# An encoder layer on eight cores: the in-projection visits the other half's token blocks first, with its inputs laid out in longer runs

## The chip, the cores and the metric

The kernel runs as one program on the 8 cores of one Trainium2 chip. The metric is the device time of the slowest core, in microseconds (us). Each core computes its own outputs from its own inputs, and no core waits for another.

## The reference

One layer on x of shape (4, 4096, 1024):

```
z = rms_norm(x) @ w_in                     # columns: q 512 | k 128 | v 128 | xr 512 | xg 512
q, k = rms_norm per head (64 wide), then 2-D rotary; attention over all 4096 tokens, 8 query and 2 key heads
xc = depthwise conv of width 4 on xr, + bias
r, i = sigmoid(xc @ wa + ba), sigmoid(xc @ wx + bx)          # one set per direction, 64-wide blocks
a = exp(8 r log_sigmoid(lambda));  u = sqrt(1 - a^2) * i * xc
h = scan of (a, u) forwards + scan backwards, along the tokens
y = concat(rms_norm(attention), rms_norm(h * gelu(xg)))
x = x + y @ w_out;  x = x + relu(rms_norm(x) @ w_up)^2 @ w_down
x = x + sigmoid(rms_norm(x) @ w_ple_gate) * (p @ w_ple_proj);  return rms_norm(x)
```

## The kernel before, in words

Each of the four sequences is shared by two cores. A core owns 2048 tokens, for which it computes the output; for the other half's 2048 tokens it needs only k, v and xr (attention and the scans go over all tokens). For the second core of a pair the host reverses the tokens, so that a core's own half always comes first.

**Blocks.** The in-projection goes over 8 blocks of 512 tokens. `own(blk)` says whether a block is the core's own: blocks 0 to 3 are. A block consists of four tiles `t` of 128 tokens. For each tile `qkv(t)` computes q, k and v with the tokens on the partitions (8 matmuls of 512 and 8 of 256 columns for an own tile, 8 of 256 alone for one of the other half). `fm_group` computes 128 features of xr (j = 0 to 3) or xg (j = 4 to 7) for the 512 tokens, 8 matmuls of 512 columns: 8 groups in an own block, 4 in another. That makes 48 groups in all; `fm_before(blk)` counts those before a block. `ssq` sums the squares of x over its features, `logs` and `columns` turn the sum into the norm's factors, `cols` transposes it, and `qk_transpose` turns q and k.

**Engines.** Each engine works through a list written out by hand, and semaphores tie the lists together. ScalarE squares x (`squares`), converts the weights to bf16 with the norm's gain (`winq` for q, k, v; the xg half of `winf`), and does `part1` (squares of q and k, v out of PSUM, the heads' factors) and `part2` (the transposed q and k out of PSUM). VectorE does `part1` (sums per head), `part2` (factors and the cosine product of the rotary), `fm_out` (xr and xg out of PSUM, times the norm's factor), `tabs` (rotary tables times gains) and the xr half of `winf`. In an own tile GpSimd does the rest of the rotary (`rotate`), in a tile of the other half VectorE does. In the other half's blocks GpSimd squares half of x; in the own ones ScalarE squares all of it.

**Queues.** SyncE issues the weights and tables, GpSimd the x blocks, which it converts from f32 to bf16 on the way (three buffers: block b + 2 is issued when block b - 1 has been read by TensorE). x rows lie 4096 tokens long in memory, so that a block is read in runs of 2 kB; the weights are rows of 1792 columns, read in runs of 2 or 3 kB; the tables are read in runs of 256 bytes. After block 7's tiles GpSimd's list goes on with a load for the last projection and 20 DRAM-to-DRAM conversions `wbf` of the later weights (`L568`), and then with the casts `xcb` of the recurrence (`L578`).

**Behind it.** The recurrence: `conv` is a matmul with diagonal matrices `dg` (20 pairs of a high and a low part, 5 for each 128 features; ScalarE makes the low parts, VectorE the high ones, in `diagonals`), VectorE adds the bias (`xc`), GpSimd casts it, TensorE makes the gates, ScalarE their functions, VectorE the scans. `gelu` of xg stands on ScalarE ahead of the gates. The first conv waits for all 48 feature groups. Then come attention and, beside and behind it, the output projections and the MLP. Neither is touched by the change, except for the form of four loads of x into `H`.

## Time and profile before

| | |
|---|---|
| median of 3 runs | 1427.59 us (1427.20 to 1498.72) |
| profiled execution | 1426.44 us |
| its span on the slowest core (core 4) | 1424.9 us (all cores: 1418.9 to 1424.9) |
| TensorE / ScalarE / VectorE / GpSimd busy | 86% / 64% / 43% / 33% of the span |
| in-projection: span's start to the first conv | 217.9 us |
| recurrence: first conv to attention | about 173 us |
| attention, output projections, MLP | about 1034 us |

The times inside the program are counted from the span's start. "Idle before" is the time for which an engine stood still ahead of an instruction, with what ended it. A group "x8" is eight instructions that follow one another. The granted clock is 1.00 where TensorE runs at 2.4 GHz and 0.50 at 1.2 GHz.

### The profile page before, as it was taken

To read this page: it belongs to the slowest core of one execution; us is meant where nothing else is said; L and a number is where in the kernel's file an instruction comes from. 1 tells how busy PE (TensorE), PEld (TensorE's weight loads), DVE (VectorE), ACT (ScalarE), POOL (GpSimd) and SP (SyncE) were. 2 spreads that over 40 slices of the span, in tenths; PEclk is the share of its full clock that TensorE was granted. 3 is DMA by queue.
4 is the path that set the end of the run, shared out by engine and by line. 5 is a ranking of instruction groups with operands and counts; after the bars stand their busy time and mean duration, and the time that the engine had idled before them with its cause. 6 is when DMAs were issued, how large, how long until landed. Compare 5 with 4: busy or idle time off the path is not lost.

```text
span 1424.9 us, 35742 instructions; the slowest of 8 cores (1418.9 to 1424.9 us)
## 1 busy us (share of the span) xinstructions
PE 1228.1 (86%) x13643; PEld 520.5 (37%) x13688; DVE 613.5 (43%) x898; ACT 908.9 (64%) x1122; POOL 464.0 (33%) x461
## 2 busy tenths in 40 slices
PE   3799998657277768999998999999889999999995
PEld 1355553212022223344433344443334443444442
DVE  1578774888851212322215342221624321364216
ACT  4444567988999998656667766667677677230014
POOL 1445541111002203432213743221464321236314
PEclk9899999977589999999999999999999999999998
DMA  8722559999910060332221342522124242354431
GB/s 187 143 38 38 79 70 118 104 113 109 113 21 1 1 207 32 98 112 99 90 100 52 98 149 91 179 91 91 60 68 150 91 149 91 119 161 175 152 141 60
DMA packets 45235, 144.03 MB, mean 101 GB/s; under 512 B 13456, under 2 KB 22800, under 8 KB 34192
## 3 DMA queue, kind: packets, MB, share of 16 engines
q1 hardware_dynamic: 32480, 110.29, 22.8%
q0 software_dynamic: 12592, 31.46, 18.4%
q8 instruction: 115, 1.88, 0.5%
q14 instruction: 48, 0.39, 0.1%
HBM read 164.81 MB, written 29.36 MB: 136 GB/s over the span
## 4 chain that ended last, share of the span: by engine, by line
PE 69%; ACT 13%; issue 7%; DVE 7%; DMA 2%; POOL 1%; DVEq 0%; ACTq 0%; SPq 0%; POOLq 0%
PE ps L676 69%; ACT PT L999 7%; ACT lr L999 2%; ACT L1006 1%; ACT la L999 1%; DMA xT<-xT 1%; DMA tabS<-ropeS 1%; DVE HF L1477 1%; DVE gz L1298 1%; DVE xc L1295 0%; DVE gz L1292 0%; DVE li L1298 0%; DVE H L1298 0%; ACT li L999 0%; DVE fgh L1292 0%
## 5 line engine op out<-in xcount | busy, mean ns | idle before, releaser
L999 ACT ACTIVATE PT<-ps,misc 128x1024 bf16<-128x1024 f32 x512 | 537.2, 1121 | 190.7 <-PE ps L676 190.6
L676 PE MATMUL ps<-hb,ring 128*32 128x512 bf16 (+1 forms) x3646 | 230.0, 384 | 10.2 <-DVE gz L1292 9.5
L676 PE MATMUL ps<-AT,ring 128*32 128x512 bf16 (+1 forms) x3033 | 232.8, 379 | 0.5 <-issue 0.2
L676 PE MATMUL ps<-QT,KT 64*128 64x512 bf16 x1024 | 171.7, 390 | 68.7 <-ACT PT L999 63.2
L676 PE MATMUL ps<-PT,VX 128*32 128x512 bf16 x3072 | 217.7, 389 | 0.1
L483 POOL TENSOR_TENSOR AT<-rl 128x512 bf16<-128x512 f32 x128 | 137.8, 1078 | 182.3 <-DVE rl L1295 181.8
L1295 DVE TENSOR_SCALAR rl<-ps 128x512 f32<-128x512 f32 x128 | 88.1, 690 | 205.4 <-PE ps L676 202.1
L1292 DVE TENSOR_TENSOR gz<-ps,rr 128x512 f32<-128x512 f32 x64 | 44.2, 691 | 276.7 <-PE ps L676 274.6
L676 PEld LDWEIGHTS ps<-AT,ring 128*32 128x32 bf16 (+1 forms) x3040 | 106.3, 97 | 115.0 <-issue 1.5
L676 PEld LDWEIGHTS ps<-hb,ring 128*32 128x32 bf16 (+1 forms) x3648 | 103.6, 98 | 118.8 <-issue 20.8
L676 PEld LDWEIGHTS ps<-QT,KT 64*128 64x128 bf16 x1024 | 38.8, 94 | 201.0 <-issue 200.5
L676 PEld LDWEIGHTS ps<-PT,VX 128*32 128x32 bf16 x3072 | 60.9, 96 | 123.8 <-issue 95.2
L676 PE MATMUL ps<-xT,winf 128*128 128x512 bf16 x371 | 93.2, 394 | 11.7 <-DVE winf L1295 6.0
L483 POOL TENSOR_TENSOR sqn<-H 128x512 f32<-128x512 f32 x49 | 51.0, 1041 | 158.0 <-DVE H L1292 125.8
L676 PE MATMUL ps<-XR,dg 128*128 128x512 bf16 x316 | 80.9, 408 | 10.2 <-ACT la L999 9.7
L999 ACT ACTIVATE hbl<-H,prm 128x512 bf16<-128x512 f32 x16 | 11.3, 720 | 105.9 <-DVE H L1292 105.9
L483 POOL TENSOR_TENSOR ysq<-y 128x512 bf16<-128x512 f32 x16 | 17.5, 1096 | 173.0 <-DVE y L1292 173.0
L676 PE MATMUL ps<-hbl,ring 128*128 128x512 bf16 x313 | 70.0, 379 | 0.5
L676 PE MATMUL ps<-xcb,wbd 128*128 128x512 bf16 x92 | 30.7, 434 | 43.9 <-ACT la L999 23.5
L578 POOL CAST xcb<-xc 128x1024 bf16<-128x1024 f32 x16 | 25.4, 1586 | 120.4 <-DVE xc L1295 120.4
L676 PE MATMUL ps<-winq,xT 128*128 128x256 bf16 (+1 forms) x380 | 62.5, 314 | 0.3
L676 PEld LDWEIGHTS ps<-xT,winf 128*128 128x128 bf16 x384 | 37.5, 101 | 51.7 <-issue 17.5
(136 smaller groups left out, 1447.4 us busy)
## 6 DMA issues: line engine op xcount, KB each, us to landing
ring<-wbf SPq DMA_DIRECT2D x80, 1024.0 KB, 4.8
wbf<-wst POOLq DMA_DIRECT2D x20, 1024.0 KB, 103.3
H<-xT SPq DMA_DIRECT2D x4, 2048.0 KB, 13.3
xT<-xT POOLq DMA_DIRECT2D x7, 1024.0 KB, 10.6
out<-H SPq DMA_DIRECT2D x24, 256.0 KB, 7.0
wsq<-w_in SPq DMA_DIRECT2D x8, 384.0 KB, 8.5
wsf<-w_in SPq DMA_DIRECT2D x8, 256.0 KB, 8.9
wsg<-w_in SPq DMA_DIRECT2D x8, 256.0 KB, 9.2
```

The source lines that it names most:

```text
L483: return e.tensor_tensor(out=out, in0=in_, in1=in_, op=ALU.mult)
L578: e.tensor_copy(out=xcb[n % 4].full(), in_=xc[n % 4].full()).then_inc(s_xcb, 1)
L676: return e.matmul(out, lhsT=lhsT, rhs=rhs, start=start, stop=stop)
L999: return e.activation(out=out, in_=in_, func=func, **kw)
L1006: e.preload_act_table_set(TABLES[names[0]])
L1292: return e.tensor_tensor(out=out, in0=in0, in1=in1, op=op)
L1295: return e.tensor_scalar(out=out, in0=in0, scalar1=s1, scalar2=None, op0=op0)
L1298: return e.scalar_tensor_tensor(out=out, in0=in0, scalar=scalar, in1=in1, op0=op0, op1=op1)
L1477: e.tensor_tensor_scan(out=o_, data0=a_, data1=u_, initial=init, op0=ALU.mult, op1=ALU.add).then_inc(s_scan, 1)
```

## The change

- **Order.** Blocks 0 to 3 are now those of the other half, blocks 4 to 7 the own ones (`own`, `first_token`, `fm_before`). The work of each kind of block stays as it was, and with it what GpSimd, ScalarE and VectorE share out in it. In block 7 the four xg groups stand behind the last tile instead of between the tiles, and `qk_transpose(31)` moves from the recurrence to the end of the in-projection.
- **Weights.** The k and v columns are loaded and converted by themselves before block 0 (`wsk`); the q columns are converted by ScalarE in block 2, two chunks after each tile, the xg columns in the same way in block 3.
- **Queues.** SyncE issues the first table ahead of the xr weights; the q weights wait for x block 1; GpSimd issues x blocks 1 and 2 together when half of the xr weights have landed, instead of after their conversion.
- **Layout.** x is laid out by block, 16 kB to a partition; the weights so that a partition has its 8 chunks in a row (runs of 4 kB, as they are loaded); both tables in one tensor, 2 kB to a partition.
- **Recurrence.** VectorE's diagonals of sets 1, 2 and 3 move behind the first two `conv` outputs; set 0 stays in the in-projection (tile 25). `gelu` waits for all 48 groups and stands behind the last `part2`.

```
     pT_d = din("pT", [256, TOK])
-    w_in = din("w_in", [D, D_IN])
-    ropeC = din("ropeC", [S_FULL, 64])
-    ropeS = din("ropeS", [S_FULL, 64])
+    w_kv = din("w_kv", [128, 2048])
+    w_q, w_xr, w_xg = din("w_q", [128, 4096]), din("w_xr", [128, 4096]), din("w_xg", [128, 4096])
+    rope = din("rope", [8 * 128, 512])
     gqk = din("gqk", [1, 256])
     prm_d = din("prm", [128, 96])
...
     A3 = Place(nc, g0, y0_at)
-    wsq = [A3.take(f"wsq{c}", 768, F32) for c in range(8)]
-    wsf = [T(nc, f"wsf{c}", 512, F32, r0 + c // 2 * 8256 + c % 2 * 2048) for c in range(8)]
-    wsg = [T(nc, f"wsg{c}", 512, F32, r0 + c // 2 * 8256 + 4160 + c % 2 * 2048) for c in range(8)]
+    wsk = A3.take("wsk", 2048, F32)
+    wsq = A3.take("wsq", 4096, F32)
+    wsf = [T(nc, f"wsf{k}", 1024, F32, r0 + k * 8256 + 4160) for k in range(4)]
+    wsg = [T(nc, f"wsg{k}", 1024, F32, r0 + k * 8256) for k in range(4)]
...
     s_hs, s_fg, s_op = [sem(f"s_hs{k}") for k in range(3)], sem("s_fg"), sem("s_op")
     def own(blk):
-        return blk < 4
+        return blk >= 4
+    def first_token(blk):
+        return (blk + 4) % 8 * 512
     def fm_before(blk):
-        return 8 * blk if blk <= 4 else 32 + 4 * (blk - 4)
+        return 4 * blk if blk <= 4 else 16 + 8 * (blk - 4)
...
             e.dma_start(out=prm.full(), in_=prm_d[:, :]).then_inc(d_prm, 16)
             e.dma_start(out=gq.full(), in_=gqk.partition_broadcast(128)).then_inc(d_prm, 16)
-            for c in range(8):
-                if c == 3:
-                    e.wait_ge(d_x0[0], 16)
-                e.dma_start(out=wsq[c].full(), in_=w_in_v[:, c, 0:768]).then_inc(d_wsq[c], 16)
+            for k in range(2):
+                e.dma_start(out=wsk.c(k * 1024, k * 1024 + 1024), in_=w_kv[:, k * 1024:k * 1024 + 1024]).then_inc(d_wsk[k], 16)
             tabs(0)
-            for c in range(8):
-                e.dma_start(out=wsf[c].full(), in_=w_in_v[:, c, 768:1280]).then_inc(d_wsf[c], 16)
-            for c in range(8):
-                e.dma_start(out=wsg[c].full(), in_=w_in_v[:, c, 1280:D_IN]).then_inc(d_wsg[c], 16)
-            for blk in range(1, 8):
+            e.wait_ge(d_x0[0], 16)
+            for k in range(4):
+                e.dma_start(out=wsf[k].full(), in_=w_xr[:, k * 1024:k * 1024 + 1024]).then_inc(d_wsf[k], 16)
+            tabs(1)
+            e.wait_ge(d_xT[1], 16)
+            tabs(2)
+            for k in range(4):
+                e.dma_start(out=wsq.c(k * 1024, k * 1024 + 1024), in_=w_q[:, k * 1024:k * 1024 + 1024]).then_inc(d_wsq[k], 16)
+            tabs(3)
+            for k in range(4):
+                e.dma_start(out=wsg[k].full(), in_=w_xg[:, k * 1024:k * 1024 + 1024]).then_inc(d_wsg[k], 16)
+            for blk in range(4, 8):
                 tabs(blk)
...
             def x_load(blk):
-                e.dma_start(out=xT[blk % 3].v(0, [[512, 8], [1, 512]]),
-                            in_=xT_v[:, :, blk * 512:(blk + 1) * 512]).then_inc(d_xT[blk % 3], 16)
+                r = first_token(blk) // 4
+                e.dma_start(out=xT[blk % 3].full(), in_=xT_d[r:r + 128, :]).then_inc(d_xT[blk % 3], 16)
             for half in range(2):
-                e.dma_start(out=xT[0].v(2048 * half, [[512, 4], [1, 512]]),
-                            in_=xT_v[:, 4 * half:4 * half + 4, 0:512]).then_inc(d_x0[half], 16)
+                r = first_token(0) // 4
+                e.dma_start(out=xT[0].c(2048 * half, 2048 * half + 2048),
+                            in_=xT_d[r:r + 128, 2048 * half:2048 * half + 2048]).then_inc(d_x0[half], 16)
...
-            e.wait_ge(s_winf, 8)
+            e.wait_ge(d_wsf[1], 16)
             x_load(1)
+            x_load(2)
...
             for t in range(32):
                 blk, i = t // 4, t % 4
-                if 4 <= blk < 7 and i == 1:
+                if blk < 4 and i == 1:
                     squares(blk + 1)
                 if own(blk):
                     rotate(t)
-                if t == 1:
-                    x_load(2)
-                if t == 3:
+                if t == 15:
                     e.wait_ge(s_winf, 8)
                     e.wait_ge(s_wing, 8)
...
                 for c in range(8):
-                    if t == 0:
-                        e.wait_ge(s_winq, c + 1)
+                    if t == 0 or t == 16:
+                        e.wait_ge(s_winq, c + 1 + t // 2)
...
-            for n in range(4):
-                fm_group(0, n, n)
-            qkv(2)
-            qk_transpose(0)
-            qkv(3)
-            qk_transpose(1)
-            for n in range(4, 8):
-                if n == 7:
-                    ssq(1)
-                fm_group(0, n, n)
-            for t in range(4, 32):
+            fm_group(0, 0, 0)
+            for t in range(2, 32):
                 blk, i = t // 4, t % 4
                 n = fm_before(blk)
                 qkv(t)
                 if i == 0:
                     cols(blk)
-                if own(blk):
+                if own(blk) and blk < 7:
                     fm_group(blk, 2 * i, n + 2 * i)
                     qk_transpose(t - 2)
                     fm_group(blk, 2 * i + 1, n + 2 * i + 1)
-                else:
+                elif blk:
                     fm_group(blk, i, n + i)
                     qk_transpose(t - 2)
+                else:
+                    fm_group(0, i - 1, i - 1)
+                    qk_transpose(t - 2)
+                    if i == 3:
+                        fm_group(0, 3, 3)
                 if blk < 7 and i == 3:
                     ssq(blk + 1)
-            qk_transpose(30)
+            for j in range(4, 8):
+                if j == 6:
+                    qk_transpose(30)
+                fm_group(7, j, fm_before(7) + j)
+            qk_transpose(31)
...
             def gelu():
-                e.wait_ge(s_fme, fm_before(4))
+                e.wait_ge(s_fme, 48)
                 table("gelu")
                 for cc in range(4):
                     act(GX[cc].full(), GX[cc].full(), AF.Gelu).then_inc(s_gelu, 1)
...
             for c in range(8):
-                e.wait_ge(d_wsq[c], 16)
-                act(winq.c(c * 768, (c + 1) * 768), wsq[c].full(), AF.Copy, scale=prm.c(P_MIX + c, P_MIX + c + 1)).then_inc(s_winq, 1)
+                e.wait_ge(d_wsk[c // 4], 16)
+                act(winq.c(c * 768 + 512, (c + 1) * 768), wsk.c(c * 256, c * 256 + 256), AF.Copy, scale=prm.c(P_MIX + c, P_MIX + c + 1)).then_inc(s_winq, 1)
             logs(0)
             columns(0)
...
-                if t == 1:
-                    for c in range(8):
-                        e.wait_ge(d_wsg[c], 16)
-                        act(winf.c(c * 1024 + 512, c * 1024 + 1024), wsg[c].full(), AF.Copy,
+                if blk == 2:
+                    for c in (2 * i, 2 * i + 1):
+                        e.wait_ge(d_wsq[c // 2], 16)
+                        act(winq.c(c * 768, c * 768 + 512), wsq.c(c * 512, c * 512 + 512), AF.Copy,
+                            scale=prm.c(P_MIX + c, P_MIX + c + 1)).then_inc(s_winq, 1)
+                if blk == 3:
+                    for c in (2 * i, 2 * i + 1):
+                        e.wait_ge(d_wsg[c // 2], 16)
+                        act(winf.c(c * 1024 + 512, c * 1024 + 1024), wsg[c // 2].c(c % 2 * 512, c % 2 * 512 + 512), AF.Copy,
                             scale=prm.c(P_MIX + c, P_MIX + c + 1)).then_inc(s_wing, 1)
-                if blk == 0 and i >= 2:
-                    part2(t - 2)
-                    squares(1, i - 2)
+                if t == 3:
+                    part2(1)
+                    squares(1, 0)
                 if blk < 7 and i == 3:
                     logs(blk + 1)
-                if t >= 4:
+                if t >= 2 and t != 3:
                     part2(t - 2)
                 if t >= 24 and t % 2 == 0:
                     diagonals((t - 24) // 2)
             part2(30)
+            part2(31)
             gelu()
-            part2(31)
...
             for c in range(8):
-                e.wait_ge(d_wsf[c], 16)
-                ts(winf.c(c * 1024, c * 1024 + 512), wsf[c].full(), prm.c(P_MIX + c, P_MIX + c + 1), ALU.mult).then_inc(s_winf, 1)
+                e.wait_ge(d_wsf[c // 2], 16)
+                ts(winf.c(c * 1024, c * 1024 + 512), wsf[c // 2].c(c % 2 * 512, c % 2 * 512 + 512), prm.c(P_MIX + c, P_MIX + c + 1), ALU.mult).then_inc(s_winf, 1)
             part1(1)
             part2(1)
-            for n in range(4):
-                fm_out(0, n, n)
-            tabs(1)
-            part1(2)
-            part2(2)
-            part1(3)
-            part2(3)
-            for n in range(4, 8):
-                fm_out(0, n, n)
-            for t in range(4, 32):
+            fm_out(0, 0, 0)
+            for t in range(2, 32):
                 blk, i = t // 4, t % 4
                 n = fm_before(blk)
                 part1(t)
-                if own(blk):
+                if own(blk) and blk < 7:
                     fm_out(blk, 2 * i, n + 2 * i)
+                elif blk:
+                    fm_out(blk, i, n + i)
                 else:
-                    fm_out(blk, i, n + i)
+                    fm_out(0, i - 1, i - 1)
                 part2(t)
-                if own(blk):
+                if own(blk) and blk < 7:
                     fm_out(blk, 2 * i + 1, n + 2 * i + 1)
+                elif t == 3:
+                    fm_out(0, 3, 3)
                 if i == 2 and blk < 7:
                     tabs(blk + 1)
-                if t >= 25 and t % 2:
-                    diagonals((t - 25) // 2)
+                if t == 25:
+                    diagonals(0)
+            for j in range(4, 8):
+                fm_out(7, j, fm_before(7) + j)
...
             conv(0)
+            diagonals(1)
             conv(1)
+            diagonals(2)
+            diagonals(3)
...
-    w_in_p = np.ascontiguousarray(w_in[:, cols])
+    w_in_p = w_in[:, cols].reshape(8, 128, D_IN).transpose(1, 0, 2)
+    part = lambda lo, hi: np.ascontiguousarray(w_in_p[:, :, lo:hi].reshape(128, 8 * (hi - lo)))
-    common = {"w_in": w_in_p, "gqk": gqk, "wst": wst.reshape(20 * 128, 4096), "w_proj": np.ascontiguousarray(wp)}
-        per_t[t] = {"prm": prm, "wbd": wbd.reshape(16 * 128, 128), "ropeC": rope[t][0], "ropeS": rope[t][1]}
+            np.stack(rope[t]).reshape(2, 8, 4, 128, 64).transpose(1, 3, 0, 2, 4).reshape(8 * 128, 512))}
-        m["xT"] = np.ascontiguousarray(np.concatenate([xo, xh]).T)
+        m["xT"] = np.ascontiguousarray(np.concatenate([xo, xh]).reshape(8, 512, 8, 128).transpose(0, 3, 2, 1).reshape(8 * 128, 4096))
```

## Rows read from the trace of the kernel before

**Rows 1.** Stretches of the trace: each engine's busy time (instructions), TensorE clock, DMA.

```profile
23.10:72.20 49.10, 37.87 (x160) 17.37 (x164) 24.03 (x47) 25.20 (x50) 16.83 (x26) 0.86 0.78 177
...
100.30:128.40 28.10, 27.94 (x162) 15.29 (x164) 23.38 (x36) 14.01 (x36) 16.32 (x17) 1.00 0.32 47
...
156.60:174.90 18.30, 15.30 (x91) 9.10 (x92) 15.33 (x30) 9.62 (x31) 9.66 (x10) 0.91 0.42 61
174.90:188.50 13.60, 13.42 (x84) 8.15 (x85) 7.70 (x24) 8.05 (x28) 5.10 (x5) 1.00 0.63 98
188.50:203.40 14.90, 14.08 (x84) 8.10 (x85) 10.98 (x31) 10.42 (x36) 4.36 (x5) 1.00 0.37 36
203.40:217.90 14.50, 11.90 (x77) 7.42 (x78) 10.72 (x37) 9.78 (x38) 10.59 (x21) 1.00 0.91 110
217.90:391.00 173.10, 105.67 (x413) 41.78 (x421) 133.81 (x97) 148.52 (x139) 25.38 (x16) 0.81 0.99 110
```

**Rows 2.** Instructions by time, 0 to 75: start, duration (us), engine, line, operation, idle before.

```profile
17.75 2.19 ACT L999 ACTIVATE sqx<-xT 128x512 bf16<-128x512 bf16 x4 [8.86 <-DMA xT<-xT]
...
20.79 2.19 ACT L999 ACTIVATE sqx<-xT 128x512 bf16<-128x512 bf16 x4 [0.85 <-DMA xT<-xT]
...
22.89 6.95 ACT L999 ACTIVATE winq<-wsq,prm 128x768 bf16<-128x768 f32 x8
...
23.12 3.57 PE L676 MATMUL ps<-sqx,ones 128*128 128x512 bf16 x8 [23.12 <-ACT sqx L999]
...
29.75 0.58 ACT L999 ACTIVATE lb<-ps 128x512 f32<-128x512 f32 x1
...
31.86 0.43 DVE L1292 TENSOR_TENSOR GCq<-tabC,gq 128x256 f32<-128x256 f32 x1 [21.55 <-DMA tabS<-ropeS]
...
36.76 3.25 DVE L1295 TENSOR_SCALAR winf<-wsf,prm 128x512 bf16<-128x512 f32 x8
...
40.15 0.59 PE L676 MATMUL ps<-xT,winf 128*128 128x512 bf16 x1 [5.96 <-DVE winf L1295]
...
40.55 0.91 POOL L479 DMA_DIRECT2D xT<-xT  x1 [34.15 <-DVE winf L1295]
...
41.40 5.00 ACT L999 ACTIVATE winf<-wsg,prm 128x512 bf16<-128x512 f32 x8
...
64.31 3.57 PE L676 MATMUL ps<-xT,winf 128*128 128x512 bf16 x8 [4.47 <-DVE GX L1292]
```

**Rows 3.** DMA: the x loads' landing times, and stretches as in rows 1.

```profile
DMA to landing us min/median/max: 10.0/12.4/23.2
...
35.00:40.00 5.00, 0.00 (x0) 0.00 (x0) 4.83 (x13) 0.63 (x2) 0.00 (x0) 0.90 1.02 340
...
167.00:170.00 3.00, 1.16 (x6) 0.81 (x7) 2.53 (x9) 1.79 (x7) 0.00 (x0) 0.79 1.22 200
```

**Rows 4.** Instructions by time in the other half's blocks: TensorE, VectorE, VectorE.

```profile
174.94 1.04 PE L676 MATMUL ps<-winq,xT 128*128 128x256 bf16 x8
...
177.00 1.90 PE L676 MATMUL ps<-xT,winf 128*128 128x512 bf16 x8
...
193.24 0.28 DVE L1292 TENSOR_TENSOR qn<-ps,sst 128x128 f32<-128x128 f32 x1
...
212.34 1.07 DVE L1295 TENSOR_SCALAR dg<-identf,misc 128x128 bf16<-128x128 f32 x5
```

**Rows 5.** Instructions by time into the recurrence: GpSimd, TensorE, ScalarE, VectorE.

```profile
204.31 9.97 POOL L568 DMA_DIRECT2D wbf<-wst  x20
...
223.91 1.04 POOL L578 CAST xcb<-xc 128x1024 bf16<-128x1024 f32 x1 [9.63 <-DVE xc L1295]
...
217.89 8.81 PE L676 MATMUL ps<-XR,dg 128*128 128x512 bf16 x40 [0.23 <-issue]
...
219.35 7.31 ACT L999 ACTIVATE GX<-GX 128x2048 bf16<-128x2048 bf16 x4
...
229.59 1.23 DVE L1298 SCALAR_TENSOR_TENSOR li<-li,xc 128x1024 f32<-128x1024 f32 x1 [1.49 <-ACT li L999]
```

More of the change, by code:

```diff
@@ L281, in build_program @@
     A2 = Place(nc, ysq_at, r0)
-    tabC = [A2.take(f"tabC{i}", 256, F32) for i in range(2)]
-    tabS = [A2.take(f"tabS{i}", 256, F32) for i in range(2)]
+    tab = [A2.take(f"tab{i}", 512, F32) for i in range(2)]
     A3 = Place(nc, g0, y0_at)
-    wsq = [A3.take(f"wsq{c}", 768, F32) for c in range(8)]
-    wsf = [T(nc, f"wsf{c}", 512, F32, r0 + c // 2 * 8256 + c % 2 * 2048) for c in range(8)]
-    wsg = [T(nc, f"wsg{c}", 512, F32, r0 + c // 2 * 8256 + 4160 + c % 2 * 2048) for c in range(8)]
+    wsk = A3.take("wsk", 2048, F32)
+    wsq = A3.take("wsq", 4096, F32)
+    wsf = [T(nc, f"wsf{k}", 1024, F32, r0 + k * 8256 + 4160) for k in range(4)]
+    wsg = [T(nc, f"wsg{k}", 1024, F32, r0 + k * 8256) for k in range(4)]
     C = Place(nc, c0, END)
@@ L366, in build_program @@
     d_prm, d_wbd, d_wp = sem("d_prm"), sem("d_wbd"), sem("d_wp")
-    d_wsq, d_wsf, d_wsg = ([sem(f"d_wsq{c}") for c in range(8)], [sem(f"d_wsf{c}") for c in range(8)],
-                           [sem(f"d_wsg{c}") for c in range(8)])
+    d_wsk, d_wsq, d_wsf, d_wsg = ([sem(f"d_wsk{k}") for k in range(2)], [sem(f"d_wsq{k}") for k in range(4)],
+                                  [sem(f"d_wsf{k}") for k in range(4)], [sem(f"d_wsg{k}") for k in range(4)])
     d_x0, d_xT, d_tab = [sem(f"d_x0{i}") for i in range(2)], [sem(f"d_xT{i}") for i in range(3)], [sem(f"d_tab{i}") for i in range(2)]
@@ L439, in x_load @@
                     e.wait_ge(d_out, 8 * 16 * (tb - 1))
-                e.dma_start(out=H[tb % 2].v(0, [[512, 8], [1, 512]]),
-                            in_=xT_v[:, :, tb * 512:(tb + 1) * 512]).then_inc(d_hx[tb % 2], 16)
+                e.dma_start(out=H[tb % 2].full(), in_=xT_d[tb * 128:tb * 128 + 128, :]).then_inc(d_hx[tb % 2], 16)
             def stores(tb):
@@ L710, in fm_group @@
                     e.wait_ge(s_winf, 8)
-                if n == 4:
+                if n == fm_before(4) + 4:
                     e.wait_ge(s_wing, 8)
@@ L1024, in squares @@
                     i_ = act(sqx.c(c * 512, (c + 1) * 512), xT[blk % 3].c(c * 512, (c + 1) * 512), AF.Square)
-                if half or blk >= 5:
+                if half or 1 <= blk <= 4:
                     i_.then_inc(s_sqx, 1)
@@ L1054, in part1 @@
                 act(sqb[k].c(so, 640), PS(b0, 0, [[1, 640 - so]]), AF.Square).then_inc(s_sq, 1)
-                if 1 <= blk < 4 and i >= 2:
+                if 4 <= blk < 7 and i >= 2:
                     squares(blk + 1, i - 2)
-                elif 4 <= blk < 7 and i == 1:
+                elif 1 <= blk < 4 and i == 1:
                     squares(blk + 1, 0)
```

39 lines of the change are left out of this document (19 added, 20 removed).

## The prediction

> **What bounds the kernel now.** I read the page first: TensorE is busy for 86% of the span and its matmuls carry the chain of waits, so time is won only where TensorE stands still or is slow. Then the stretches [rows 1]. The three own blocks after the first are alike and the middle one stands for them: 28.1 us, TensorE busy for 27.9 at clock 1.00. Nothing can be won there. The first block takes 49.1 us from the first matmul (23.1) to the start of the second, 21.0 more than the others, and TensorE starts only at 23.1. The other half's blocks take 18.3, 13.6, 14.9 and 14.5; the second shows what one costs when nothing stalls. So the in-projection, 217.9 us to the first conv, holds 23.1 + 21.0 + 4.7 + 1.3 + 0.9 = 51 us that aren't steady matmul work. The recurrence [rows 1] is bound by ScalarE and VectorE (148.5 and 133.8 of 173.1 us); the change gives them nearly the same work.
>
> Next the first 75 us in order of time [rows 2]. The second half of x block 0 is there at 20.8 (call it X); ScalarE squares it, converts eight chunks of 768 columns until 29.8, and only then gets to the norm's logarithm. VectorE has waited for its tables until 31.9. It converts the xr weights from 36.8 to 40.0, TensorE starts their groups at 40.15 after 6.0 us of idleness, which is X + 19.4. x block 1 is issued at 40.55. At 64.3 TensorE has stood for another 4.5 us.
>
> **The change, part by part.** I follow TensorE from X' (the new X).
>
> *X itself.* Before it the queues carry 1.05 MB of x (as written) and some 1.2 MB of weights and constants, after the change as much. Nothing shows the new layout, so it is bounded: pure x loading moves 200 GB/s, pure weight loading 340 [rows 3], which makes 5.2 + 3.5 us behind a start at about 3, so X' = 12 at best; at worst the runs don't matter and X' = 20.8. DMA has no other work then and is far below those rates, so I take the middle, 17.0: a gain of **3.8**.
>
> *Until the first xr group.* After X': squares 2.2; k and v conversions, 8 chunks of 256 columns. A chunk costs 0.87 at 768 columns (6.95/8, rows 2) and 0.63 at 512 (5.00/8), so 0.38 at 256: 3.0 instead of 6.95. The sum of squares is out of TensorE at X' + 5.75, the logarithm starts there and not at X + 9. Column factors 1.85 later, as before; then the first tile, now one of the other half: squares and sums about 0.9, factors 0.8, and on VectorE four operations of 0.28 [rows 4] with their hand-overs, 1.4, instead of 6 larger ones. The tables are issued ahead of the wait for x, so the wait to 31.9 goes: X' + 10.7. Conversion of the xr weights 3.25 [rows 2]; they are issued at X' - 3 and 2.1 MB at 340 GB/s takes 6.2 us, so they are covered by 5 us; without that cover the difference would stand here. First group at X' + 14.0 instead of X + 19.4: **5.4**.
>
> *Block 0.* 13.6 as for a block of the other half less the two tiles' projections already done (two of about 0.9, rows 4), plus about 2.5 for a slow clock (the first groups before the change ran right after idleness, like these), plus 1.6 because ScalarE squares half of x block 1 (2.2) only after tile 3. x block 1 has been under way since X' + 3. Block 1 starts at X' + 30.
>
> *Blocks 1 to 3.* The first 13.6. In blocks 2 and 3 ScalarE also converts 8 chunks of 512 columns, 5.0 us [rows 2], and was busy for 8.05 in such a block [rows 1]: 13.1 of 13.6, in order and with waits. I take 15.0 each; if all of it overlapped it would be 13.6, if none of it 18.6. Block 4 starts at X' + 73.6. The 18.3 us that the first block of the other half needs now (the rotary passes from GpSimd to VectorE there, while GpSimd squares) has no counterpart: VectorE rotates from the start, and the pass the other way needs nothing that is late.
>
> *Blocks 4 to 7.* 3 x 28.15, then 26.4 (no sum of squares for a next block). Between block 7's tiles only one group stands instead of two: TensorE needs 28.1/4 less one group of 1.8 and the sum of squares, about 4.9 us per tile; VectorE 23.4 per four tiles [rows 1], less four `fm_out` (0.6 each) and the next block's tables (1.6), so some 4.8. That is tight; I add 1.5. What was hidden and stays so: ScalarE's diagonals, under 28 us of TensorE. The four trailing groups cover the rotary of tile 31, which is part of why the last block has TensorE busy for 11.9 of 14.5 us now [rows 1]; ahead of it one `fm_out` and a transpose remain, 0.85. First conv: 17.0 + 73.6 + 84.5 + 26.4 + 1.5 + 0.85 = **203.8** instead of 217.9.
>
> *The recurrence.* VectorE makes 15 diagonals there, 3 x 1.07 [rows 4], in gaps: it is free from 220 until its first gate product at 229.6 [rows 5], and the conv outputs take 1.3 each. I cost them at nothing; without the cover they are 3.2. `gelu` starts at about the same distance from the first conv (1.3 for the table, 7.3 for four), so the gates come as now. GpSimd is the queue that is crossed: its 20 `wbf` issues took 9.97 us and stood 14 us ahead of the first conv, with 9.6 us of idleness behind them [rows 5]. Now they stand behind `rotate(31)`, which ends some 3 us before block 7 does, at about 200; with the projection's weights (0.6) GpSimd is free at 210.6. The first `xcb` is due 6.0 after the first conv (223.9 - 217.9), at 209.8: 0.8 late, while TensorE is in the convs for 8.8. Cost nothing. The conversions themselves run 170 us at a DMA share of 0.99 [rows 1] and are wanted long after. `H` loads and stores stand beside attention: nothing.
>
> *x loads.* A load takes 10.0 us alone and up to 23.2 beside others [rows 3]. Between X' + 3 and block 4 the DMA engines must bring x blocks 1 to 4 (8 us each while moving), 6.3 MB of weights at 340 GB/s (18.5) and tables (2): 52.5 us of 70. It fits, with a quarter to spare.
>
> **Sum.** 217.9 - 203.8 = 14.1. The profiled execution (1426.4; span 1424.9 and 1.5 around it) would be 1412.3. The median of the runs stands 1.15 higher, so I predict 1427.6 - 14.1 = **1413.5**.
>
> **The rivals.**
> 1. *The layout doesn't do what it says* (X' = 20.8): 3.8 less, 1417.3. For it: the runs were 2 kB already, and a lone load reached 200 GB/s with them [rows 3]. Against: the tables' 256-byte runs go, and the first 20 us stay far below those 200.
> 2. *The start is better*: X' = 12.0 and the conversions hidden (2 x 1.4): 7.8 more, 1405.7. The Trainium skill, DMA: Bandwidth & Descriptors, Anatomy of one DMA, has about 2.0 us plus the bytes over 436 GB/s for a DMA that GpSimd issues; by it X' would be some 4 us earlier still and the time about 1402. The trace doesn't agree: a lone x load takes 10.0 us for 1.05 MB written, or 2.1 MB read.
> 3. *GpSimd's issues stretch.* At the price of an x issue (0.91, rows 2) instead of 0.50 the 20 take 18.2, `xcb` is 9 us late, of which the convs hide 3: 1419.5. The Trainium skill, SBUF — State Buffer, Who interferes with whom, says that VectorE in certain modes locks GpSimd out of a shared port and so out of writing descriptors; the diagonals now fall among these issues. In the trace 20 issues went through at 0.50 beside a VectorE busy for 10.7 of 14.5 us, one set of diagonals among them.
> 4. *x loads pace the first half* (slower). Now blocks of 13.6 to 15 us each need a new x block, beside all the weights. If each took the 23.2 us of the slowest load, blocks 1 to 3 would take 69.6 instead of 43.6: 26 - 14.1, or 11.9 slower, 1439.5. It decides against the kernel from 19.2 us per block ((43.6 + 14.1) / 3). At 16 to 19 us it eats part of the gain: 1420 to 1427. For it: a DMA share of 1.0 wherever loads overlap now. Against: the budget above, and that slowest load had 256-byte table runs beside it.
>
> **How the numbers follow.** My forecast 0.60 (its own range 1408 to 1419, from the bounds of X', of the conversions and of block 7), rival 1 0.13, rival 2 0.10, rival 3 0.04, rival 4 in part 0.08, in full 0.05. To leave out no more than 2 in 10 the range reaches from rival 2's better half, 1403, over rivals 1 and 3 into rival 4 in part, 1424. A measurement of this kernel tells 2% from no change, that is 1399 and 1456. Under 1399 only the tail of rival 2 comes, 0.03; over 1456 only x loads slower than any seen, 0.02; the rest, 0.95, is within.
>
> **What the profile will show.** The second squares start at 17 or so; the first xr group 14 us later; the stretch up to the first group of xg (block 4) 74 us after X'; own blocks 28.1 as now; first conv near 204; POOL's idle time ahead of the first `xcb` gone; the recurrence 173 us as before. I would be wrong if DMA waits appear at the starts of blocks 1 to 4, if block 7 runs above 30 us, or if the recurrence grows by more than 1 us.

## The result, and the profile after the change

The changed kernel takes **1418.53 us** (median of 4 runs, 1416.23 to 1419.46) against 1427.59 before. The ratio is **0.9935, 95% interval 0.9912 to 0.9959**: 9 us faster, less than 2%. (The kernel before had single runs up to 1592 us in which one die ran at a lower clock; comparisons leave such runs out.) The forecast was 1413.5, a gain of 14.1; its range was 1403 to 1424. So the direction came as forecast, and the gain was over-sized by 5 us.

The profiled execution after took 1416.23 us. The spans of its cores:

```profile
core 0: 1414.4 us, clock 0.958
core 1: 1414.7 us, clock 0.956
core 2: 1408.1 us, clock 0.961
...
core 7: 1407.2 us, clock 0.961
```

The sum of the prediction was made for core 4, the slowest of before; the page after is of core 1. Keep that in mind for what follows. The stretches of core 1, cut at the starts of the blocks, for comparison with [rows 1]. Behind its length each has the busy us and the number of instructions of TensorE, its weight loads, VectorE, ScalarE and GpSimd, then TensorE's clock, the DMA share and GB/s:

```profile
18.90:48.80 29.90, 20.28 (x90) 10.37 (x91) 13.94 (x34) 11.04 (x34) 6.24 (x7) 0.83 0.92 224
48.80:62.30 13.50, 13.50 (x86) 8.19 (x85) 7.27 (x23) 7.88 (x27) 4.62 (x5) 1.00 0.83 184
62.30:77.50 15.20, 13.93 (x86) 8.07 (x85) 10.94 (x28) 12.17 (x36) 4.76 (x5) 1.00 0.55 93
77.50:91.90 14.40, 13.85 (x85) 8.08 (x84) 9.39 (x27) 11.85 (x36) 4.08 (x4) 1.00 0.56 88
91.90:119.60 27.70, 27.70 (x157) 14.87 (x156) 20.74 (x36) 13.81 (x36) 12.46 (x21) 1.00 0.28 53
...
147.70:175.90 28.20, 28.20 (x166) 15.31 (x165) 25.25 (x41) 16.86 (x47) 16.58 (x17) 1.00 0.20 20
175.90:206.10 30.20, 27.28 (x167) 15.08 (x166) 24.59 (x37) 15.08 (x45) 22.90 (x28) 1.00 0.05 9
206.10:381.30 175.20, 105.46 (x420) 41.87 (x420) 138.84 (x105) 149.71 (x139) 31.82 (x30) 0.82 1.01 113
```

The other half's blocks 1 to 3 take 13.5, 15.2 and 14.4 us, at full clock and with TensorE nearly never idle. None of them waits for x: TensorE's longest wait there is 1.8 us, for ScalarE's squares. Three own blocks follow at 27.7 to 28.2, the last one takes 30.2, and the first conv starts at 206.1. The last stretch is the recurrence. Its 175.2 us are not to be held against the 173.1 of [rows 1], which end 1.8 us ahead of attention's first exponentials; up to these, core 4 took 174.9 before.

The start of core 1, by instruction (start, duration, engine, line, operation, idle before and what ended it), against [rows 2]:

```profile
12.28 2.19 ACT L996 ACTIVATE sqx<-xT 128x512 bf16<-128x512 bf16 x4 [4.38 <-DMA xT<-xT]
16.62 2.19 ACT L996 ACTIVATE sqx<-xT 128x512 bf16<-128x512 bf16 x4 [2.16 <-DMA xT<-xT]
18.72 3.28 ACT L996 ACTIVATE winq<-wsk,prm 128x256 bf16<-128x256 f32 x8
...
25.63 0.17 ACT L996 ACTIVATE colS<-ps 128x4 f32<-128x4 f32 x1 [1.69 <-PE ps L674]
...
17.36 0.42 DVE L1293 TENSOR_TENSOR GCk<-tab,gq 128x256 f32<-128x256 f32 x1 [8.04 <-DMA tab<-rope]
...
28.49 5.60 DVE L1296 TENSOR_SCALAR winf<-wsf,prm 128x512 bf16<-128x512 f32 x8
...
30.42 4.57 POOL L482 TENSOR_TENSOR sqx<-xT 128x512 bf16<-128x512 bf16 x4 [8.89 <-DMA xT<-xT]
...
34.24 3.57 PE L674 MATMUL ps<-xT,winf 128*128 128x512 bf16 x8 [7.73 <-DVE winf L1296]
```

The tables are there at 17.4 where they came at 31.9, ScalarE's conversions take 3.28 instead of 6.95, and still TensorE waits for the same thing as before: VectorE's conversion of the xr weights. It begins only when VectorE has done part 2 of tile 0. On this core it takes 5.60 us; on the seven others it takes 3.25. Here GpSimd's squares of x block 1 start in the middle of it, at 30.4, and they too take 4.57 instead of the 4.05 of core 0, where they start behind it, at 35.0 (core 0's VectorE, then its GpSimd):

```profile
29.59 3.25 DVE L1296 TENSOR_SCALAR winf<-wsf,prm 128x512 bf16<-128x512 f32 x8
...
35.01 4.05 POOL L482 TENSOR_TENSOR sqx<-xT 128x512 bf16<-128x512 bf16 x4 [9.39 <-DMA xT<-xT]
```

The end of the in-projection and the start of the recurrence: TensorE, then GpSimd, then VectorE, against [rows 5]:

```profile
201.13 3.61 PE L674 MATMUL ps<-xT,winf 128*128 128x512 bf16 x16 [1.85 <-DVE GX L1293]
...
206.11 8.81 PE L674 MATMUL ps<-XR,dg 128*128 128x512 bf16 x40 [1.08 <-DVE GX L1293]
...
217.63 1.02 PE L674 MATMUL ps<-xcb,wbd 128*128 128x512 bf16 x4 [1.85 <-POOL xcb L576]
...
202.82 9.75 POOL L566 DMA_DIRECT2D wbf<-wst  x20
212.50 1.11 POOL L576 CAST xcb<-xc 128x1024 bf16<-128x1024 f32 x1
...
211.90 2.19 DVE L1296 TENSOR_SCALAR dg<-identf,misc 128x128 bf16<-128x128 f32 x5
...
216.23 2.90 DVE L1296 TENSOR_SCALAR dg<-identf,misc 128x128 bf16<-128x128 f32 x10
```

The 20 issues take 9.75 us, 0.49 each, as before; the first `xcb` comes right behind them.

**Where the time went: all eight cores.** A page shows the slowest core, and in this kernel the cores differ. I took five points from each core's trace (attention is its first exponential on ScalarE) and give the mean of the eight (us):

| | second squares of x0 (X) | first xr group | first conv | attention | span |
|---|---|---|---|---|---|
| before, core 4 (base of the sum) | 20.8 | 40.2 | 217.9 | 392.8 | 1424.9 |
| before, mean | 19.7 | 38.4 | 214.7 | 390.2 | 1421.6 |
| before, run again, mean | 19.7 | 38.4 | 213.8 | 389.1 | 1421.9 |
| after, mean | 17.9 | 33.0 | 204.9 | 380.0 | 1412.3 |
| after, run again, mean | 18.4 | 32.9 | 205.0 | 380.2 | 1413.7 |

Between the means the gain is 1.3 to 1.9 at X, 5.4 to 5.5 at the first group, 8.8 to 9.8 at the first conv, and 7.9 to 9.6 in the span. From first conv to attention it is 175.3 before and 175.2 after.

### The profile page after: what moved, and what is told of

Read it like the earlier page. It is cut to its first block, busy times and chain, and to the rows that moved or that the text cites. A ratio compares the mean times of both kernels' runs of the same rounds, so it can differ in the third digit from the quotient of the medians.

```text
span 1414.7 us, 35797 instructions; the slowest of 8 cores (1407.2 to 1414.7 us)
## 1 busy us (share of the span) xinstructions
PE 1226.3 (87%) x13688; PEld 519.3 (37%) x13688; DVE 617.1 (44%) x898; ACT 908.1 (64%) x1126; POOL 465.6 (33%) x465
## 4 chain that ended last, share of the span: by engine, by line
PE 71%; ACT 13%; issue 7%; DVE 6%; DMA 1%; POOL 1%; DVEq 0%; ACTq 0%; POOLq 0%
PE ps L674 71%; ACT PT L996 7%; ACT lr L996 2%; ACT L1003 1%; ACT la L996 1%; DMA xT<-xT 1%; DVE HF L1479 1%; DVE gz L1299 1%; ACT sqx L996 0%; DVE H L1299 0%; DVE gz L1293 0%; DVE xc L1296 0%; DVE li L1299 0%; DVE li L1293 0%; DVE fgh L1293 0%
## 5 line engine op out<-in xcount | busy, mean ns | idle before, releaser
L674 PE MATMUL ps<-hb,ring 128*32 128x512 bf16 (+1 forms) x3648 | 229.9, 384 | 10.5 <-DVE gz L1293 9.9
L674 PEld LDWEIGHTS ps<-hb,ring 128*32 128x32 bf16 (+1 forms) x3648 | 103.5, 98 | 119.0 <-issue 20.8
L614 POOL TENSOR_TENSOR sumh<-sumh,sqn 128x512 f32<-128x512 f32 x42 | 54.1, 1287 | 6.0
```

The costliest lines, as they stand in the source:

```text
L614: q.on(e.tensor_tensor(out=sum_h.full(), in0=sum_h.full(), in1=sq_n[d % 2].full(), op=ALU.add))
L674: return e.matmul(out, lhsT=lhsT, rhs=rhs, start=start, stop=stop)
```

## The experiments

They ran in four groups, each with its own runs of the kernel before: b_again, b_layout, a_oldxw and a_winf_first; a_again, a_diag_early, a_blk7_inter and a_winf_sq; a_casts_early, a_best_x1 and a_best_all; best_again. From the second group on, the runs of the kernel before scattered (1425 to 1446 us), which makes the intervals wide and pulls the ratios down. There I compare medians with the changed kernel of the second group, 1417.81; for the third and fourth groups that is a comparison between groups.

### b_again: the kernel before, unchanged

> The kernel before, unchanged. In its first trace core 4, the slowest and the one the sum was made on, reached the first conv at 217.9 us, while the eight cores' mean was 214.7; after the change the mean is 204.9. Theory (a luckless core was taken as the base): in a new trace the mean is again 214 to 216, and the first conv of core 4 lies inside the others' spread (213 to 217) instead of at its end. Rival (core 4 starts slower than the others by nature): it is again the latest, by 1.5 us or more. Time ratio 1.00 under both.

1427.16 us, ratio 1.0003 (0.9993 to 1.0012). The first conv of two of its cores:

```profile
215.81 8.81 PE L676 MATMUL ps<-XR,dg 128*128 128x512 bf16 x40 [0.26 <-issue]
...
218.50 8.81 PE L676 MATMUL ps<-XR,dg 128*128 128x512 bf16 x40 [0.23 <-issue]
```

The first is core 4, the second core 7, which was the slowest core this time (1425.4). Core 4 was the second latest, 2.0 above the mean of 213.8 (just under the 214 to 216 expected), so this trace alone doesn't clear it. The spans do: in 22 runs of the kernel before, the mean spans of the eight cores are 1421.5 to 1422.2, with core 4 the lowest, and the slowest core of a run stands 2.6 above the mean. Which core is the slowest changes from run to run, and that one is on the page. In the two traces before and the two after, it was also the latest at the first conv; but a late start need not be all of it: in a_again's trace it makes 1.6 of 4.8 us.

### a_again: the changed kernel, unchanged

> The changed kernel, unchanged. Two traces of the kernel before have the first conv at 214.7 and 213.8 as the cores' mean and at 217.9 and 218.5 on the core that was also the slowest of its program; the one of the changed kernel 204.9. Theory: what counts is the mean shift, some 9 to 10 us; mean first conv 204 to 206, ratio 0.993 to 0.9945. Rival (the forecast of 14.1 was right and the first measurement low): ratio 0.990 to 0.9915.

1417.81 us, ratio 0.9897 (0.9835 to 0.9958), with the row in the table above. The mean first conv, 205.0, is where the theory has it; the ratio lies below the theory's 0.993 to 0.9945 and inside the rival's range, but its interval holds both. What decides is the time itself, 1417.81 beside 1418.53 in the first four runs: the gain of 9 repeats and that of 14.1 doesn't. Over 10 runs of the changed kernel (these 6 and the first 4) the mean of the cores is 1413.6, against 1421.9 before: a gain of **8.3 us in the mean core**. The slowest stands 3.1 above it instead of 2.6, so the slowest core gained 7.8.

### b_layout: the layout alone, on the kernel before

```diff
-                e.dma_start(out=xT[blk % 3].v(0, [[512, 8], [1, 512]]),
-                            in_=xT_v[:, :, blk * 512:(blk + 1) * 512])...
+                e.dma_start(out=xT[blk % 3].full(), in_=xT_d[blk * 128:blk * 128 + 128, :])...
-                e.dma_start(out=tabC[sl]..., in_=ropeC[gl:gl + 512, :]...)
-                e.dma_start(out=tabS[sl]..., in_=ropeS[gl:gl + 512, :]...)
+                e.dma_start(out=tab[sl].full(), in_=rope[blk * 128:blk * 128 + 128, :])
```

The weights in the same way; order, splits and issue places as before.

> The kernel before with the layout alone: x in runs of 16 kB, xr and xg weights in runs of 4 kB, tables in runs of 2 kB; order, waits and diagonals as before. Theory: x block 0 lands some 2 us earlier and the tables no longer hold VectorE until 31.9, so the first xr group comes 2 to 4 us earlier and the time falls by 2 to 4 us (ratio 0.997 to 0.9985). Rival 1 (the layout does nothing): first xr group within 1 us of the before kernel's mean of 38.4, ratio 1.00. Rival 2 (the layout is the main gain): 8 us or more.

1424.57 us, ratio 0.9988 (0.9979 to 0.9997); means X 17.6, first group 36.1, first conv 212.0. Its waits in the first 45 us (engine, tile and line, what it waited for: us, times, longest):

```profile
DVE GCq L1281 <- DMA tab<-rope: 16.8, 1, 16.8
...
PE ps L665 <- DVE winf L1284: 5.3, 1, 5.3
```

The layout moves X by 2.1 and takes 5 us off the wait for the tables (21.6 before), but TensorE's wait for the xr weights is 5.3 against 6.0. Of 2.1 to 2.3 us at X and at the first group, 1.8 are left at the first conv against b_again (2.7 against the first trace before). Rival 1 (the layout does nothing) falls; the layout alone is worth some 2 us, the low end of what was expected.

### a_oldxw: the changed order, with the layout of before

```diff
-                e.dma_start(out=xT[blk % 3].full(), in_=xT_d[r:r + 128, :])...
+                e.dma_start(out=xT[blk % 3].v(0, [[512, 8], [1, 512]]), in_=xT_v[:, :, r:r + 512])...
-                e.dma_start(out=tab[sl].full(), in_=rope[r:r + 128, :])...
+                e.dma_start(out=tab[sl].v(0, ...), in_=ropeC[gl:gl + 512, :]...)...
+                e.dma_start(out=tab[sl].v(256, ...), in_=ropeS[gl:gl + 512, :]...)...
```

The weights in the same way.

> The changed kernel with x, weights and tables read in their old short runs (2 kB for x and 1 to 2 kB for weights, 256 bytes for tables), everything else as changed. Theory: it loses what the layout gives, 2 to 4 us, nearly all before the first xr group (33.0 becomes 35 to 37), and keeps 6 to 8 us of the gain. Rival 1: no loss. Rival 2: it falls back to the time before, as x loads of 2 kB runs can't keep up with blocks of 14 us; then waits on x loads show at the starts of blocks 1 to 4.

1419.59 us, ratio 0.9956 (0.9944 to 0.9968); means X 19.9, first group 34.5, first conv 206.6. X is back where it was, the first conv 1.6 later than with both; the first group comes at 34.5 where 35 to 37 was expected, and no block waits for x. So the order with its new waits and conversions makes 6.3 us of the gain by the ratio, and the layout some 1.6 to 1.8 in either kernel, a little less than the 2 to 4 expected.

### a_winf_first: the xr weights converted ahead of tile 0

```diff
-            part1(0)
-            part2(0)
             ... (VectorE converts the eight chunks of winf)
+            part1(0)
+            part2(0)
```

> The changed kernel with VectorE converting the xr weights ahead of the first tile's sums instead of behind its rotary. In the changed kernel VectorE is idle for 8 us there, the weights have landed by about 23 and TensorE waits 5.4 us for the conversion on seven of eight cores. Theory (the order of VectorE's list holds TensorE): first xr group at 26 to 28 instead of 33.0, first conv 4 to 6 us earlier, ratio to the kernel before 0.989 to 0.991. Rival (x block 1 comes next as the bound): the first group comes earlier, but the sum of squares of block 1 waits and the first conv gains less than 2 us.

1414.91 us, ratio 0.9924 (0.9911 to 0.9937). The wait for `winf` is gone: TensorE goes from the projections straight into the first group, at 27.4 in the mean instead of 33.0. Only 2.9 of those 5.6 us are left at the first conv (202.0), less than the 4 to 6 of the theory and more than the rival's 2. TensorE on its slowest core, and a stretch of it:

```profile
26.20 1.89 PE L674 MATMUL ps<-xT,winf 128*128 128x512 bf16 x8
...
39.38 3.57 PE L674 MATMUL ps<-sqx,ones 128*128 128x512 bf16 x8 [3.37 <-ACT sqx L996]
```

```profile
39.00:46.00 7.00, 6.62 (x26) 3.55 (x27) 0.00 (x0) 1.35 (x5) 2.89 (x3) 0.57 1.03 241
```

The sum of squares of block 1 now waits 3.4 us for ScalarE's squares (3.4 to 5.9 on the eight cores), and in the stretch from there TensorE runs at 0.57, close to the lower level of 1.2 GHz: eight matmuls of 128x512 take 3.57 us there and 1.89 in the row above. A new wait took the place of the removed one, and it also cost clock.

### a_winf_sq: besides, ScalarE's squares of block 1 inside tile 3

```diff
-                elif 1 <= blk < 4 and i == 1:
+                elif 1 <= blk < 4 and i == 1 or t == 3:
                     ... (squares of the next x block)
-                    squares(1, 0)
```

> The kernel with the weight conversion first, and ScalarE's half of the squares of x block 1 moved from behind tile 3's work into it, where ScalarE stood idle for 2.5 us. With the conversion first alone TensorE waited 3.4 us for these squares, ran the next 16 matmuls at the lower clock, and only 2.9 of the 5.6 us won at the first group were left at the first conv. Theory (these squares are the next bound): that wait falls under 1 us, first conv 3 to 4 us earlier (198 to 199), ratio 0.989 to 0.991. Rival (x block 1 itself comes too late): the wait moves to the load and less than 1 us is won.

1410.71 us, ratio 0.9846 (0.9791 to 0.9901), 7.1 below the changed kernel of the same group; first conv 197.3 in the mean, span 1404.8. The interval leaves open whether the gain over the kernel before is 2%; best_again below narrows it to less. Its slowest core:

```profile
29.07 1.89 PE L674 MATMUL ps<-xT,winf 128*128 128x512 bf16 x8
...
40.44 3.43 PE L674 MATMUL ps<-sqx,ones 128*128 128x512 bf16 x8 [2.36 <-POOL sqx L482]
...
46.02 1.67 PE L674 MATMUL ps<-xT,winf 128*128 128x512 bf16 x7 [0.16 <-issue]
```

The wait for ScalarE is gone, 2.4 us for GpSimd's half of the squares are left here (1.6 to 3.3 on five cores, under 0.5 on the other three). So the wait under 1 us that the theory wanted came on three cores only, but the first conv comes even earlier than its 198 to 199. Both edits together give the 7.7 us at the first conv, of which the first alone gave 2.9. The second edit alone wasn't run.

### best_again: a_winf_sq once more

> The kernel with the weight conversion first and the squares of x block 1 within tile 3, once more and unchanged, as the comparison of its first runs was wide (0.979 to 0.990). Theory (mean first conv 197.3 against 214.3 before, 17 us, of which 16 reach the end): median 1409 to 1412, ratio 0.988 to 0.990. Rival (a lucky chip): 1413 or more, ratio 0.991 or above.

1412.13 us, ratio 0.9883 (0.9840 to 0.9926); first conv 197.3. Together with a_winf_sq, its 12 runs lie between 1409.2 and 1413.0, below every run of the changed kernel (1416.2 to 1420.1) and of the kernel before. It is the fastest version here.

### a_diag_early: the three sets of diagonals back in the in-projection

```diff
-                if t == 25:
-                    diagonals(0)
+                if t >= 25 and t % 2:
+                    diagonals((t - 25) // 2)
...
-            diagonals(1)
...
-            diagonals(2)
-            diagonals(3)
```

> The changed kernel with VectorE's diagonals of sets 1 to 3 back in the in-projection, after tiles 27, 29 and 31. Theory (VectorE is full in block 7: 4.90 us per tile against 4.61 of TensorE's, and has gaps in the recurrence): two of the sets lengthen block 7, first conv 1.5 to 2.5 us later, the recurrence as long as before, ratio 0.001 to 0.002 worse than the changed kernel's. Rival (the recurrence pays for them now): the recurrence 2 to 3 us shorter and the sum unchanged or better.

1424.86 us, ratio 0.9937 (0.9895 to 0.9978); first conv 211.9 instead of 205.0, so **6.9 later**, and the median 7.0 above the changed kernel. The expected 1.5 to 2.5 was too small by far. The rival fell too: the recurrence, now free of these diagonals, takes 175.3 as with them. VectorE, GpSimd and then TensorE of core 4:

```profile
188.27 2.29 DVE L1296 TENSOR_SCALAR dg<-identf,misc 128x128 bf16<-128x128 f32 x5
...
188.55 1.31 POOL L534 TENSOR_TENSOR qr<-sq,t 128x512 bf16<-128x512 f32 x1 [0.36 <-DVE sq L1293]
...
200.28 2.28 DVE L1296 TENSOR_SCALAR dg<-identf,misc 128x128 bf16<-128x128 f32 x5
...
196.99 2.38 PE L674 MATMUL ps<-xT,winf 128*128 128x512 bf16 x8 [1.99 <-DVE XR L1293]
203.31 6.16 PE L674 MATMUL ps<-xT,winf 128*128 128x512 bf16 x16 [3.40 <-DVE GX L1293]
```

A set of five took 1.07 us in a block of the other half [rows 4], where GpSimd stood idle or issued DMAs, and takes 2.0 to 2.3 on every core here, where GpSimd does rotary passes at the same time. The conversion of `winf` on core 1 above, 5.60 beside GpSimd's squares and 3.25 on core 0 without, shows the same. The Trainium skill, SBUF — State Buffer, Who interferes with whom, says that VectorE and GpSimd share one pair of ports under an exclusive lock; both pairs of rows agree with that. VectorE is busy for 25.25 of 28.2 us in block 6 and 24.59 of 30.2 in block 7, so nearly all of 3 x 2.2 = 6.6 us lands on the path, as longer waits of TensorE for VectorE in block 7. In the old order the same three sets stood in short blocks with 1.07 each and room beside them (VectorE busy for 11.0 of 14.9 us and 10.7 of 14.5, [rows 1]). So this small part of the change matters: with the new order, leaving the diagonals where they were would have taken most of the gain away.

### a_blk7_inter: block 7 with its groups between the tiles, as the other own blocks

```diff
-                if own(blk) and blk < 7:
+                if own(blk):
                     fm_group(blk, 2 * i, ...); qk_transpose(t - 2); fm_group(blk, 2 * i + 1, ...)
...
-            for j in range(4, 8):
-                if j == 6:
-                    qk_transpose(30)
-                fm_group(7, j, fm_before(7) + j)
+            qk_transpose(30)
             qk_transpose(31)
```

> The changed kernel with block 7's xg groups between its tiles, as in blocks 4 to 6, and both last transposes behind the last tile. Theory: TensorE no longer waits 2.9 us for VectorE's trailing outputs, but the rotary of tile 31 (about 7 us behind its projection) is covered by two groups only, 3.5 us: TensorE stands 3 to 5 us before the first conv, first conv 0 to 2 us later than in the changed kernel. Rival (the trailing groups cost more than they cover): first conv 2 us or more earlier.

1421.84 us, ratio 0.9925 (0.9886 to 0.9963): 4.0 us slower than the changed kernel. TensorE of its slowest core, and the stretch of the convs:

```profile
207.79 0.58 PE L703 MATMUL ps<-identb,qr 128*128 128x128 bf16 x4 [4.06 <-POOL qr L536]
...
208.28 11.12 PE L674 MATMUL ps<-XR,dg 128*128 128x512 bf16 x40
```

```profile
208.30:219.30 11.00, 11.00 (x43) 4.48 (x42) 4.05 (x6) 9.36 (x7) 10.64 (x21) 0.79 1.10 130
```

The first conv starts only 1.2 later in the mean, but the recurrence takes 178.0 instead of 175.2. Without groups behind the last tile TensorE waits 4.1 us for its rotary pass, and the 40 conv matmuls then run at 0.79 and take 11.12 instead of 8.81 (10.0 to 11.2 on the eight cores). Of the 4.0 us that this edit costs, 2.8 stand behind the first conv and only 1.2 ahead of it, since the waits for the trailing outputs (1.85 and 1.08) are gone.

### a_casts_early: the 20 issues ahead of `rotate` in tiles 24 to 27

```diff
+                if 24 <= t < 28:
+                    for j in range(5 * (t - 24), 5 * (t - 24) + 5):
+                        e.dma_start(out=wbf_d[j * 128:(j + 1) * 128, :], ...)...
...
-            for i in range(20):
-                e.dma_start(out=wbf_d[i * 128:(i + 1) * 128, :], ...)...
```

> The changed kernel with GpSimd's 20 issues of later weights moved out of the recurrence's way: five behind each tile of block 6, where GpSimd stands idle for 2 to 3 us per tile, and the projection's weights behind tile 28. In the changed kernel they end at 212.6, half a microsecond behind the first conv output they delay, and TensorE waits 1.9 us for the second cast. Theory (crossing that queue cost next to nothing): first cast 0.5 us earlier, TensorE's wait stays, as the second cast waits for VectorE; time within 1 us of the changed kernel's. Rival 1 (the crossing cost 2 us or more): ratio better by 0.0015 or more. Rival 2 (GpSimd has no room in block 6): rotary and transposes late, blocks 6 and 7 longer by 2 us or more.

1419.97 us, ratio 0.9886 (0.9828 to 0.9945), 2.2 above the changed kernel of the second group; first conv 205.6, attention 381.7 (205.0 and 380.2 there). Taking the issues out of the way of `xcb` gains nothing, so their place behind `rotate(31)` costs nothing that this edit could win back. Moving them early seems to cost a little; that rests on a comparison between groups. One issue takes 0.50 here too.

### a_best_x1: a_winf_sq, and x blocks 1 and 2 issued earlier

```diff
-            e.wait_ge(d_wsf[1], 16)
+            e.wait_ge(d_x0[1], 16)
             x_load(1)
             x_load(2)
```

> Conversion of the xr weights first, squares of x block 1 within tile 3, and x blocks 1 and 2 issued as soon as x block 0 has landed, not when half of the xr weights have. Without the last part TensorE waited for GpSimd's squares of x block 1 (2.4 us in the slowest core's trace). Theory (x block 1 is the bound there): that wait falls below 1 us and the first conv comes 1 to 2 us earlier (197.3 becomes 195.5 to 196.5). Rival (the x loads take their share from the xr weights): the first xr group comes 1 us or more later and nothing is left of it.

1419.57 us, ratio 0.9880 (0.9814 to 0.9945), 9 above a_winf_sq. VectorE of its slowest core:

```profile
25.58 0.88 DVE L1295 TENSOR_SCALAR winf<-wsf,prm 128x512 bf16<-128x512 f32 x2 [0.37 <-DMA wsf<-w_xr]
33.12 0.88 DVE L1295 TENSOR_SCALAR winf<-wsf,prm 128x512 bf16<-128x512 f32 x2 [6.66 <-DMA wsf<-w_xr]
```

With the x loads on their way the last piece of the xr weights comes 6.7 us late; the first group is back at 32.5 and the first conv at 202.2 instead of 197.3. The cores also spread more: the first group lies between 29.0 and 37.4, against 25.7 and 29.1 in a_winf_sq. That is what the rival for this run said. In the mean of the cores (1411.8) this kernel is still 1.8 faster than the changed one; its slowest core is not, because of the spread.

### a_best_all: a_best_x1 and a_casts_early in one

> The kernel before this one with GpSimd's 20 issues in block 6 as well. Theory: as the kernel without them, within 1 us; ratio to the kernel before 0.987 to 0.989. Rival: the DMA engines start the 170 us of conversions 20 us earlier and so delay nothing, while GpSimd is free when the convs end, and 2 us more are won.

The edit is the sum of the two diffs above. 1420.30 us, ratio 0.9889 (0.9814 to 0.9963), first conv 205.7. The time is within 1 us of a_best_x1, as its theory has it, and the rival's 2 us more weren't won; the first conv is 3.5 later than there, which I can't explain from these runs.

## Why the gain was smaller than forecast

**The step that failed is the first term of the sum, 217.9.** I subtracted my milestone from core 4's, and core 4 was the core with the latest first conv in that execution: 3.2 us later than the mean of the eight, 3.6 later than the mean of both profiled executions, which is 214.3. My own terms were built from ordinary, mostly best rows (28.1 for an own block, 13.6 for one of the other half), so the difference set the luck of the slowest core against a core without any. The change doesn't take that luck away: the slowest core stands 2.6 above the mean before and 3.1 after. With 214.3 as its first term the same sum gives a gain of 10.5 and 1417.1 us; measured were 1418.5 and, again, 1417.8. This is the larger part of the miss.

Step by step, means of the eight cores against what was forecast:

- *X.* Forecast 17.0, found 17.9 and 18.4; the forecast gain of 3.8 was 1.3 to 1.9. b_layout and a_oldxw show that the layout makes all of it. The middle between the bounds was too hopeful by 1 us, and core 4's 20.8 was 1.1 above its mean.
- *X' to the first group.* Forecast 14.0, found 15.1 and 14.5. The order of events was as forecast: conversions 3.28 (3.0), tables early, xr weights covered. The first k/v projection took 1.91 us on core 1 and the next 1.05, and the column factors came at X' + 9.0 where 7.6 was meant; my sum had none of the lower clock there. The conversion of `winf` took 3.25 on seven cores, as forecast; on core 1 it met GpSimd's squares, now that x block 1 comes early, and took 5.60.
- *Blocks 0 to 3.* Forecast 59.6 from the first group to block 4, on core 1 91.9 - 34.2 = 57.7. Blocks 1 to 3: 13.5, 15.2, 14.4 against 13.6, 15, 15.
- *Blocks 4 to 7.* 27.7, 28.1, 28.2 against three of 28.15. Block 7 and the wait ahead of the conv: 30.2 against 26.4 + 1.5 + 0.85 = 28.75, so the sign of being wrong, a block 7 above 30, is just met if that wait is counted in (29.1 without). It was called tight and is: VectorE sets the pace, and TensorE waits 1.85 and 1.05 to 1.08 for it on every core.
- *First conv.* Forecast 203.8, found 204.9 and 205.0 in the mean: 1.1 late over 204 us, though not by getting every term: the first group came 1.9 later than forecast, and from there to the first conv it took 0.8 less. The means of the two executions each are 9.3 apart, which is 14.1 less the base's 3.6 and these 1.1.
- *The recurrence.* Unchanged, 175.3 and 175.2. The 15 diagonals came at no cost (a_diag_early has 175.3 without them), although they take 5.1 us there and not 3.2. The issues came at no cost too (0.49 each; a_casts_early). The second `xcb` is 1.85 late for TensorE, which changes nothing behind it.
- *Behind it.* From attention to the end the mean is 1031.4 and 1032.8 before, 1032.3 and 1033.5 after. Some 0.8 may be given back there; two executions each don't tell, and it stays open.

**The rivals.** Rival 1 fell in its strong form: the layout helps, by 1.6 to 1.8 of its 3.8. Rival 2 (a better start) fell at X. But its other part, the conversions off the path, is what a_winf_first and a_winf_sq reached by order alone. Rival 3's price didn't come: the issues took 0.49 each. Whether diagonals would stretch them stays untested, as the diagonals began at 211.9 on core 1, only 0.7 us before the last issue ended. What did stretch is the other side, VectorE's diagonals beside GpSimd's tensor operations (1.07 to 2.3), where I had priced them by the other half's rows. Rival 4 fell: no block of the first four waited for x. Where x loads did compete, in a_best_x1, they hit the weights.

A thing the profile of before did show and I passed over: in [rows 2] TensorE waits for `winf`, not for the layout or for ScalarE. The change leaves VectorE's order at that place as it was. Asking which wait ends last after the change, and what VectorE does just ahead of it, would have led to a_winf_first, and its trace to the 7 us of a_winf_sq.

## What to carry over

Before a milestone of the profiled core is subtracted from a forecast one, look at the same milestone on all cores and start from the mean: the page is of the slowest core, and slow by chance. When work is moved away from a full engine, price it at what it costs where it would have stood, beside that stretch's neighbours. A wait removed at the start uncovers the next one (here the squares, then GpSimd's half), and is worth its length only once that one has gone too.

## What the runs showed of the hardware that I had not expected

- The same program starts unevenly: the first conv lies between 213.0 and 217.9 us over the eight cores in one execution of the kernel before and between 210.7 and 218.5 in another, and which core is the latest changes.
- VectorE's conversions from f32 to bf16 slow down beside GpSimd's tensor operations: five of 128x128 from 1.07 to 2.0 to 2.3 us, eight of 128x512 from 3.25 to 5.60. Beside DMA issues of GpSimd one didn't: a set at 1.07 stood among the 20 issues [rows 4, 5].
- An idle TensorE can cost more than the wait: after 4.1 us of idleness the next 40 matmuls ran at clock 0.79 and took 2.3 us longer; after 3.4 us a stretch of 7 us ran at 0.57, near the lower level. After the two waits of 1.85 and 1.08 ahead of the conv in the changed kernel, the same 40 matmuls took their 8.81.
- Tables in runs of 2 kB instead of 256 bytes, x in runs of 8 and 16 kB instead of 2, and weights in runs of 4 kB gave 1.6 to 1.8 us in all.
